# Dilated queries and keys projected token-major, and the rotary key from 64 small float32 products

### What does this kernel compute?

```python
def second_block(x, positions, ...):
    xn = rms_norm_2(h, norm_mix_g)
    proj = jnp.einsum('bsd,de->bse', xn, w_in)
    qa, ka, va, c_q, c_kv, k_rope = jnp.split(proj, cuts, axis=-1)   # 512, 512, 512, 768, 256, 32 columns

    qa = rms_norm_2(qa.reshape(b, s, 8, 64), qnorm_a_g)
    ka = rms_norm_2(ka.reshape(b, s, 8, 64), knorm_a_g)
    va = va.reshape(b, s, 8, 64)
    out_a = dilated_attention(qa, ka, va, rel_bias).reshape(b, s, 512)

    ...
    k_rope_h = jnp.broadcast_to(k_rope[:, :, None, :], (b, s, 8, 32))
    kb = jnp.concatenate([k_nope, k_rope_h], axis=-1)
    qb = rms_norm_2(qb, qnorm_b_g)
    kb = rms_norm_2(kb, knorm_b_g)
    # the last 32 channels of each head of qb and kb are rotated by the positions
    kb = jnp.concatenate([kb[..., :64], apply_rope(kb[..., 64:], positions)], axis=-1)
    out_b = causal_block_attention(qb, kb, vb).reshape(b, s, 512)
    ...
```

### What was edited?

The dilated queries and keys become token-major: their units are loaded by rows (each transfer takes half of the columns of two stored units), ScalarE evacuates both token tiles with the token's factor and squares them, VectorE sums the squares per head with two reductions, GpSimd raises the sums to the power, VectorE scales the keys, and TensorE transposes queries and keys to channels. The small products that summed the squares, the copies that spread the factors and their 8 transposes go, and so does VectorE's iteration for a square root. The rotary key's 24 float32r products of 256 columns become 64 float32 products of 32 columns (tokens stationary, 32 tokens each), with the gain multiplied into the weights by VectorE; the raw key is then rotated with tokens in the partitions, by a table transposed from the angles.

```diff
+VB_BANKS = (2, 1)
 def by_rows(u):
-    return U_GA <= u < U_WB or U_WA <= u < U_WOUT
+    return U_GA <= u < U_WB or U_WA <= u < U_WOUT or U_QA <= u < U_KR or U_KA <= u < U_VA
...
             if u == U_UK:
                 return keys_part(v)
+            if u == U_KR:
+                return v[:, u % SLOTS, D:]
...
+            def dilated_factors(part):
+
+                pool.wait_ge(sem("sa_eps"), part + 1)
+                hs = slice(8 * part, 8 * part + 8)
+                nc.gpsimd.tensor_tensor(rh2[:, :, hs], ms2[:, :, hs], half_s[:, 0:1].unsqueeze(1).broadcast_to([P, 2, 8]), ALU.pow)\
+                    .then_inc(sem("sa_fac"), 1)
...
+            def heads_evac(u0, dst, sq):
+
+                filled(u0 + 1)
+                if u0 == U_KA:
+                    for t in range(2):
+                        A(sq[:, t, :], ps[(u0 + t) % RING][:, :], ACT.Square, scale=rtok[:, 2, t:t + 1]).then_inc(sem("sa_sq"), 1)
+                for t in range(2):
+                    evac(u0 + t, dst[:, t, :], ACT.Copy, scale=rtok[:, 2, t:t + 1])
+                if u0 == U_QA:
+                    for t in range(2):
+                        act.wait_ge(sem(f"evac{(u0 + t) % RING}"), FILLS[u0 + t][(u0 + t) % RING] + 1)
+                        A(sq[:, t, :], dst[:, t, :], ACT.Square).then_inc(sem("sa_sq"), 1)
+
+            def rope_keys():
+
+                act.wait_ge(sem("kr_mm"), 1)
+                for t in range(2):
+                    src = ps[7][:, 32 * t:32 * t + 32]
+                    A(krt_sq[:, t, :], src, ACT.Square, scale=rtok[:, 2, t:t + 1], accum_out=rs[:, 16 + t:17 + t])
+                    ins = A(kraw[:, t, :], src, ACT.Copy, scale=rtok[:, 2, t:t + 1])
+                ins.then_inc(sem("krt"), 1)
+
+            def heads_keys(j):
+
+                act.wait_ge(sem("sa_turned"), 3 + j)
+                A(ka[:, 2 * j:2 * j + 2, :], two(ps[3 + j][:, :]), ACT.Copy, scale=gqk[:, 0:1]).then_inc(sem("ka_n"), 1)
...
-            heads_sq(0)
-            heads_sq(1)
             latents_hi(1)
             latents_hi(2)
+            heads_evac(U_QA, qa_tok, qa_sq)
+            rope_keys()
             act.wait_ge(sem("vb_mm"), 1)
-            evac(U_KR, vb[:, 0, :], ACT.Copy, b=(U_KR + 1) % RING)
+            evac(U_KR, vb[:, 0, :], ACT.Copy, b=VB_BANKS[0])
             ahead(U_QA + 1)
             latents_hi(3)
             filled(U_KR)
-            evac(U_KR, vb[:, 1, :], ACT.Copy, b=(U_KR + 2) % RING)
+            evac(U_KR, vb[:, 1, :], ACT.Copy, b=VB_BANKS[1])
...
+            def dilated_sums(part):
+
+                dve.wait_ge(sem("sa_sq"), 2 * part + 2)
+                sums = ms2[:, :, 8 * part:8 * part + 8]
+                link(V.reduce_sum(sums, (qa_sq, ka_sq)[part].rearrange("p s (h c) -> p s h c", c=64), AX))
+                V.tensor_scalar(sums, sums, *((1.0, 64 * EPS), (1.0 / 64, EPS))[part], ALU.mult, ALU.add).then_inc(sem("sa_eps"), 1)
+
+            def heads_queries():
+
+                for j in range(2):
+                    dve.wait_ge(sem("sa_turned"), 1 + j)
+                    V.tensor_copy(qa[:, 2 * j:2 * j + 2, :], two(ps[5 + j][:, :])).then_inc(sem("qa_n"), 1)
+
+            def heads_scaled():
+
+                dve.wait_ge(sem("sa_fac"), 2)
+                for t in range(2):
+                    evacuated(U_KA + t)
+                k4 = ka_tok.rearrange("p s (h c) -> p s h c", c=64)
+                V.tensor_tensor(k4, k4, rh2[:, :, 8:16].unsqueeze(3).broadcast_to([P, 2, HEADS, 64]), ALU.mult).then_inc(sem("ka_s"), 1)
...
+            def dilated_turned(tok, bank):
+
+                for c in range(4):
+                    for t in range(2):
+                        last = nc.tensor.transpose(ps[bank + c // 2][:, (c % 2) * T + t * P:(c % 2) * T + (t + 1) * P],
+                                                   tok[:, t, c * P:(c + 1) * P], ident)
+                    if c % 2:
+                        last.then_inc(sem("sa_turned"), 1)
+
+            def queries_ready():
+
+                for u in (U_QA, U_QA + 1):
+                    pe.wait_ge(sem(f"evac{u % RING}"), FILLS[u][u % RING] + 1)
+                dilated_turned(qa_tok, 5)
+
+            def keys_ready():
+
+                pe.wait_ge(sem("ka_s"), 1)
+                dilated_turned(ka_tok, 3)
...
-            two_tiles(U_QA, 8, between=latent_stats)
-            latent_bc()
-            two_tiles(U_QA + 1, 8)
+            token_major(U_QA, 8, beside=lambda i: latent_stats() if i == 11 else None, between=latent_bc, rows=True)
...
-            bank_free(u, u % RING)
-            for k in range(8):
-                last = mm3(ps[u % RING][:, 0:T], u % SLOTS, k * P, 8 + k, k == 0, k == 7)
+            pe.wait_ge(sem("norm_bcs"), before("bcs", "c") + 1)
+            for s in range(2):
+                for k in range(8):
+                    for e in range(0, P, 32):
+                        last = mm(ps[7][e:e + 32, 32 * s:32 * s + 32], x[:, k, s * P + e:s * P + e + 32], krw[:, k, :],
+                                  start=k == 0, stop=k == 7, skip_group_check=True)
             last.then_inc(sem("kr_mm"), 1)
             pe.wait_ge(sem("act_lo"), before("lo", "c") + 1)
             for s in range(2):
-                b = (u + 1 + s) % RING
+                b = VB_BANKS[s]
                 bank_free(u, b)
...
-            two_tiles(U_KA, 8)
-            two_tiles(U_KA + 1, 8)
-            token_major(U_VA, 8, inside=dilated_bc, beside=dilated_stats)
+            token_major(U_KA, 8, between=queries_ready, rows=True)
+            token_major(U_VA, 8, inside=keys_ready)
```

More of the change, by code:

```diff
@@ L112, in banks_of @@
     if u == U_KR:
-        return tuple(range(RING))
+        return VB_BANKS
     return (u % RING,)
@@ L197, in by_rows, with row_pair @@
 def by_rows(u):
-    return U_GA <= u < U_WB or U_WA <= u < U_WOUT
+    return U_GA <= u < U_WB or U_WA <= u < U_WOUT or U_QA <= u < U_KR or U_KA <= u < U_VA
+def row_pair(u):
+    first = U_KA if U_KA <= u < U_VA else u - u % 2
+    return first, u - first
 QUERY_STEPS = (((0, 0), (0, 1), (0, 2), (0, 3), (0, 4)),
@@ L403, in build_blocks @@
         qa, ka = view(8, 4), view(12, 4)
-        sqA, kxA = view(16, 8), view(16, 4, 512)
+        qa_sq, ka_sq = view(16, 4, 512), view(20, 4, 512)
+        ka_tok, qa_tok = view(72, 4, 512), view(76, 4, 512)
         va, vb = view(24, 4, 512), view(28, 4, 512)
@@ L414, in build_blocks @@
         krt, krt_sq = (work[:, 87 * T + a:87 * T + a + 64].rearrange("p (s c) -> p s c", s=2) for a in (128, 192))
-        krope = view(47, 1)
+        krope = work[:, 47 * T:47 * T + 128].rearrange("p (s c) -> p s c", s=2)
         ms, rh = (nt[:, 2 * i:2 * i + 2, :].rearrange("p a n -> p (a n)") for i in range(2))
+        ms2, rh2 = (v[:, 0:32].rearrange("p (s h) -> p s h", s=2) for v in (ms, rh))
         LATENTS = (3, 0, 1, 2)
@@ L421, in build_blocks @@
         cosk, sink, turnq = (view(80 + i, 1) for i in range(3))
-        kr, krs = view(84, 1), view(85, 1)
+        krw = work[:, 83 * T:84 * T].rearrange("p (k c) -> p k c", c=32)
+        turnk = view(84, 1)
+        kraw, krt_a, krt_b = (work[:, 85 * T + 64 * i:85 * T + 64 * i + 64].rearrange("p (s c) -> p s c", s=2) for i in range(3))
         ang, red = view(86, 1), view(87, 1)
@@ L444, in _ @@
                 if by_rows(u):
+                    first, half = row_pair(u)
                     for i in range(2):
                         dst = raw[:, u % SLOTS, 1024 * i:1024 * i + 1024].rearrange("p (n c) -> p n c", n=2)
-                        src = w[stored(u - u % 2 + i)].rearrange("p (n c) -> p n c", n=2)[:, :, columns(u % 2)]
+                        src = w[stored(first + i)].rearrange("p (n c) -> p n c", n=2)[:, :, columns(half)]
                         sp.dma_start(dst, src).then_inc(sem(f"raw_in{u % SLOTS}"), 16)
@@ L472, in _ @@
             pool.dma_start(sgw_s, sgw).then_inc(sem("sgw_in"), 16)
-            pool.dma_start(sgb_s, sgb).then_inc(sem("sgb_in"), 16)
+            pool.dma_start(sgb_s, sgb).then_inc(sem("sgw_in"), 16)
             def token_factors(n):
@@ L536, in _ @@
             pool.wait_ge(sem("scr_out"), 16)
-            pool.dma_start(bias[:, :, :], bass.AP(scratch.tensor, 0, [[1, P], [512, HEADS], [1, T]])).then_inc(sem("bias_in"), 16)
+            pool.dma_start(bias[:, :, :], bass.AP(scratch.tensor, 0, [[1, P], [512, HEADS], [1, T]])).then_inc(sem("scr_out"), 16)
             pool.dma_start(ang[64:96, 0, :].bitcast(I32), pos[0:1, :].broadcast_to([32, T])).then_inc(sem("p_in"), 16)
@@ L563, in rotate @@
                 pool.wait_ge(sem("q_rot"), n)
+            dilated_factors(0)
+            dilated_factors(1)
             head_factors("sk", 32, 16)
-            pool.wait_ge(sem("krt"), 1)
+            pool.wait_ge(sem("krt"), 2)
             for g in range(2):
@@ L571, in _ @@
             pool.wait_ge(sem("p_in"), 32)
-            for s in ("bias_in", "maskb_in"):
-                pool.wait_ge(sem(s), 16)
+            pool.wait_ge(sem("scr_out"), 32)
```

(58 more changed lines are left out.)

### What did one profiled run look like?

One profiled execution on the slowest core, in us unless ns is written; L12 is line 12 of the kernel. 1 busy time (PEld: TensorE's weight loads), 2 busy tenths in 40 slices (PEclk: granted clock), 3 DMA queues, 4 the chain that ended last, 5 costly groups with the idle time before them and its releaser, 6 DMA issues.

```text
span 809.6 us, 13913 instructions
## 1 busy us (share of the span) xinstructions
PE 801.1 (99%) x5972; PEld 709.1 (88%) x5972; DVE 573.8 (71%) x719; ACT 462.6 (57%) x606; POOL 102.7 (13%) x80
## 2 busy tenths in 40 slices
PE   9999999999999999999999999999999999999998
PEld 7999988788888998888888799997899988888886
DVE  6868995996666677666676687699867865555653
ACT  7679774564534674545545565456787644444442
POOL 1102780671000000000000010000430000000000
PEclk9999999999999999999999999999999999999999
DMA  9744443444553555555455554545322555555541
GB/s 325 290 157 167 163 166 133 157 158 155 170 207 114 234 178 188 179 204 191 177 205 187 181 204 166 208 157 160 134 85 98 215 172 193 208 175 189 208 156 52
DMA packets 36221, 143.05 MB, mean 177 GB/s; under 512 B 9362, under 2 KB 11426, under 8 KB 22208
## 3 DMA queue, kind: packets, MB, share of 16 engines
q1 hardware_dynamic: 34976, 138.69, 49.0%
q0 software_dynamic: 1040, 3.43, 1.2%
q10 hardware_dynamic: 144, 0.04, 0.0%
HBM read 141.08 MB, written 1.06 MB: 176 GB/s over the span
## 4 chain that ended last, share of the span: by engine, by line
PE 94%; ACT 2%; DMA 2%; DVE 1%; issue 1%; SPq 1%; POOL 0%
PE ps L1900 8%; PE ps L1901 7%; PE ps L1902 7%; PE ps L2310 7%; PE ps L2303 7%; PE ps L2215 6%; PE ps L2217 6%; PE ps L2216 6%; PE ps L1968 5%; PE ps L1971 5%; PE ps L1974 5%; PE ps L2308 4%; PE ps L2305 4%; PE ps L2076 2%; DMA raw<-w 1%; PE ps L1926 1%
## 5 line engine op out<-in xcount | busy, mean ns | idle before, releaser
L1117 DVE TENSOR_TENSOR wlo<-raw,whi 128x2048 fp32r<-128x2048 f32 (+1 forms) x128 | 291.1, 2276 | 86.9 <-ACT whi L586 85.6
L586 ACT ACTIVATE whi<-raw 128x2048 fp32r<-128x2048 f32 (+1 forms) x128 | 242.6, 1896 | 117.8 <-DMA raw<-w 117.6
L1900 PE MATMUL ps<-xx,whi 128*128 128x256 f32 x504 | 145.0, 288 | 1.0 <-issue 0.7
L1901 PE MATMUL ps<-xx,whi 128*128 128x256 f32 x504 | 142.6, 283 | 0.0
L1902 PE MATMUL ps<-xx,wlo 128*128 128x256 f32 x504 | 142.5, 283 | 0.0
L1900 PEld LDWEIGHTS ps<-xx,whi 128*128 128x128 f32 x504 | 96.6, 192 | 2.5 <-issue 1.3
L1901 PEld LDWEIGHTS ps<-xx,whi 128*128 128x128 f32 x504 | 96.6, 192 | 0.1
L1902 PEld LDWEIGHTS ps<-xx,wlo 128*128 128x128 f32 x504 | 96.6, 192 | 0.0
L2215 PE MATMUL ps<-whi,xx 128*128 128x512 f32 x216 | 84.1, 390 | 0.0
L2216 PE MATMUL ps<-whi,xx 128*128 128x512 f32 x216 | 84.1, 389 | 0.0
L2217 PE MATMUL ps<-wlo,xx 128*128 128x512 f32 x216 | 84.0, 389 | 0.0
(11 more groups left out here) (314 smaller groups left out, 1310.4 us busy)
## 6 DMA issues: line engine op xcount, KB each, us to landing
raw<-w SPq DMA_DIRECT2D x109, 1024.0 KB, 4.8
raw<-w SPq DMA_DIRECT2D x34, 512.0 KB, 4.9
raw<-w SPq DMA_DIRECT2D x8, 256.0 KB, 5.5
x<-xT SPq DMA_DIRECT2D x4, 256.0 KB, 5.5
work<-bias_scratch POOLq DMA_DIRECT2D x1, 1024.0 KB, 7.9
raw<-w SPq DMA_DIRECT2D x4, 192.0 KB, 3.3
out<-x SPq DMA_DIRECT2D x3, 256.0 KB, 2.5
raw<-w SPq DMA_DIRECT2D x3, 240.0 KB, 3.5
```

Of the source, the lines that this page charges most:

```text
L586: A(hi, full, ACT.Copy).then_inc(sem("hi_ready"), 1)
L1117: V.tensor_tensor(lo, full, hi.bitcast(F32), ALU.subtract)\
L1900: mm(out, hi, xh[:, tile, :], start=start, stop=False, skip_group_check=skip)
L1901: mm(out, hi, xl[:, tile, :], start=False, stop=False, skip_group_check=skip)
```

### What were the times without the change?

| | |
|---|---|
| time, median of 3 runs | 813.55 us (811.12 to 815.53) |
| the profiled execution | 811.38 us, span 809.6 us |
| TensorE products (PE) | busy 801.1 us, 99% |
| TensorE weight loads (PEld) | busy 709.1 us, 88% |
| VectorE (DVE) | busy 573.8 us, 71% |
| ScalarE (ACT) | busy 462.6 us, 57% |
| GpSimd (POOL) | busy 102.7 us, 13% |
| chain that ended last | PE 94%, ACT 2%, DMA 2%, DVE 1%, issue 1%, SPq 1% |
| granted TensorE clock | 9 of 10 or more in each of 40 slices, 1.00 in the stretches of the change |

### What was predicted before the run?

The prediction took TensorE to bound the kernel around the dilated keys and values: about 2.6 us less work there and a new wait of about 0.7 us made 2 us less, 811.6 us, range 808.8 to 814.8.

### Faster or slower?

Run time went up by 0.58%.

| | before | after |
|---|---|---|
| time, median of 8 runs each | 811.97 us (811.12 to 815.53) | 817.83 us (815.49 to 819.86) |
| ratio to before, 95% interval | | 1.0058 (1.0043 to 1.0073) |
| profiled execution, span | 811.38 us, 809.6 us | 818.38 us, 816.6 us |
| PE busy | 801.1 us, 99% | 801.2 us, 98% |
| DVE, ACT, POOL busy | 573.8, 462.6, 102.7 us | 570.5, 466.3, 109.4 us |

The account below looks back on a forecast made before the run.

Parts of the forecast that it names:

- The way to a slower kernel: Longer ScalarE and VectorE chains or later row-wise loads delay unit splits, stopping TensorE 7 us: 818 us; chance of slower 0.09.
- the key chain should end before TensorE reaches its transposes: Dilated keys: squares, reduction, power and scaling end before TensorE's transposes, three quarters through the values; no wait counted.
- The wait for a bank: Keys' second token tile needs bank 1, which ScalarE frees 0.5 to 1 us late: a wait of about 0.7 us.
- The work on TensorE: Around dilated keys and values: 5.39 us removed, 2.82 us added, so about 2.6 us less on the path.
- the rotary key: Its 24 products, 2.88 us, go; 64 float32 products of 32 columns, about 0.76 us, come.
- eight transposes: The 8 transposes of spread factors, 1.03 us, go; 16 of the same size, 2.06 us, come.
- a group of sums: Two groups of 64 products that sum squares are removed from TensorE, 0.74 us each.
- the projections: Same columns either way, half as many products of twice the width: counted as nothing.
- VectorE's time buys nothing: Around dilated keys and values TensorE is busy all 23.50 us, VectorE 22.17, so VectorE savings gain nothing by themselves.
- TensorE's savings count in full: TensorE bounds the kernel there, so only its own work, about 2.6 us less, and any new wait count.

### Why was the prediction wrong?

The forecast was a gain of 2 us, under half a per cent, to 811.6 us. The time rose by 0.58%, about 4.7 us, to 817.83 us, outside the range of 808.8 to 814.8 us. The way to a slower kernel that the forecast named (longer chains through ScalarE and VectorE, or later loads, 818 us) is in part right in its first cause, but it was given as unlikely and with delayed splits as the means, and the chain that did it went through GpSimd. That its 818 us is nearly the measured time is luck.

**The main cause.** TensorE waited 3.14 us for the dilated keys, because the chain that scales them goes through a power on GpSimd that takes 3.80 us for 16 elements in each partition; and after that idle time TensorE ran at 1.2 GHz for some 3.5 us, which cost another 1.6 us. (These are figures of the profiled execution; in three of the eight executions the clock did not fall, and they took 815.49 to 816.74 us against 817.54 to 819.86 for the others.) With a multiplication in place of that one power (the keys' factor left out) the ratio to the kernel before went from 1.0058 to 0.9999, and the part of the trace from the first dilated values' product to the first product of the heads from 17.03 to 12.74 us. With products put in so that TensorE was busy through the same wait, that part was 15.41 us: so in the traces the clock alone cost 1.6 us (the ratio, 1.0043 in place of 1.0058, gives 1.2 us, with intervals that overlap). Wait and clock together are 4.7 us; the other new waits, 2.4 us for a bank and 0.2 for the latents' sums, were about paid for by the work that TensorE saved.

**The step that failed: "the key chain should end before TensorE reaches its transposes".** This chain (squares, sums per head, power, scaling of the keys) was asserted to be in time and not summed. The squares were ready at about 551 us, but VectorE's reduction stood behind the rotary operations and a split of 2.29 us in its order, and began at 554.05; then 1.21 us of reduction, 0.17 for the scaling, 3.80 us of power, 1.23 us to scale the keys: 560.6 us, while TensorE was there at 557.5. The Trainium skill, "DVE: scalar operands, raw-bit mode, write accounting and state across instructions", section 5, calls VectorE's queue one in-order queue, and the trace agrees: ready squares waited 2.9 us behind rotary operations and a split. In the kernel before, GpSimd's power had taken no place on this path at all, since VectorE did the root by an iteration of 11 small operations from 551.85 to 554.3, 2.4 us in all. To move it to GpSimd saved VectorE work and lengthened the path. The power was the only link of the chain that a run took away. The 2.9 us that the squares waited is nearly as long as TensorE's wait, and no run put the reduction ahead of the split, so how much that order alone would give back is not shown.

**The clock was missing from the prediction.** A wait of 3 us was not foreseen, and so neither was what follows it. The granted clock read 1.00 up to the wait and 0.50 behind it. By the Trainium skill, "TensorE: Matmul & The Clock Gate", part 1, a clock gate takes an idle TensorE down to 1.2 GHz; the profiled execution agrees, and with TensorE busy through the wait the clock stayed at 2.4 GHz. But the changed kernel kept a mean granted clock of 1.000 in three of eight executions.

**The wait for a bank was right in kind and too small.** I forecast 0.7 us at the keys' second token tile; it was 0.85 us there, and 1.52 us more at the second attention's values, for the same bank, as ScalarE's first evacuation of the queries stood behind passes over latents that VectorE had scaled only behind a split: it began at 533.26 us, about 3 us after TensorE was done with the queries. With ScalarE evacuating first both were gone, a wait of 1.37 us for the low part of the values' first unit stood in their place, and the ratio was 1.0031 in place of 1.0058. From the statistics of the second block's norm to the first dilated values' product it was 46.16 us in the changed kernel and 44.58 with that order, and 44.60 in the kernel before.

**The work on TensorE was about right in sum.** I forecast 2.6 us less. From the statistics of the block's norm to the first product of the heads the time grew by 4.80 us with 5.72 us of new waits and 1.6 us of half clock in it, so the work fell by about 2.5 us. An estimate from the starts of products, where each gap is 0.1 to 0.2 us longer than the idle time that the trace gives for it, comes to about 3 us. Inside the sum the rotary key was mis-sized, 1.23 us for 0.76, since such a float32 product leaves two records in the trace and I read records as products. I took durations, which include the pipeline, where the path counts from start to start: eight transposes, removed or new, are 0.79 us at full clock and not 1.03, and a group of sums 0.66 and not 0.74. And the projections, which I counted as nothing, gave a little: a unit has 48 products 0.12 us apart before and 24 products 0.23 us apart after.

**That VectorE's time buys nothing, and that TensorE's savings count in full, was wrong.** VectorE was busy 22.17 of 23.50 us around the keys and values, and ended the low part of the values' first unit 0.06 us before TensorE began on it. TensorE showed no wait, but it had no slack either: most of what it saved ahead of that product turned into a wait for VectorE. With the rotary key alone changed, TensorE's work fell by 1.65 us and a wait of 1.26 us appeared; the ratio was 0.9993 with an interval on both sides of 1. With VectorE's split put ahead of its operations on the rotary angles the wait was gone and the way from those statistics to the heads 1.25 us shorter, though the times could not show it. And with the cheap multiplication and ScalarE evacuating first put together into the full change, that way was 1.0 us shorter than before (ratio 0.9986) and not by all of the work saved, again with 1.36 us of wait for that split.

**The token-major form is not the cause.** Token-major products and loads by rows are not slower by themselves: both queries' units took 12.4 us in the changed kernel (517.80 to 530.16, with the statistics and their copies in it) and 12.5 before, and the full change with a multiplication in place of the keys' power ran at the time of the kernel before.

### What carries over to other kernels?

A TensorE without waits can still have no slack: before counting a saving on it, look at each operand that it reads behind the saving, and at when the other engine finished it; here 0.06 us apart in the timeline. Where a change lengthens a chain across engines, add it up in the order of each engine's own queue, with every operation's own duration from the trace, and take none for cheap because it is small. A wait of TensorE of 3 us can cost more than itself: here the slower clock came, by the mean granted clock, in five of eight executions and took 1.6 us in the profiled one, and it belongs in the sum with a chance of its own.

### What did the hardware show that I had not expected?

- GpSimd's power with 16 elements in each partition took 3.80 us, and 2.92 us for the queries; a multiplication of the same shape took 1.11 us, and the power of 4 elements 1.02 us. Why the keys' power takes longer than the queries', by the same 0.88 us in each of three traces that have both, is not shown.
- After the 3.1 us without products, products ran at a granted clock of 0.50 for some 3.5 us in the changed kernel, and for some 5.8 us in the one in which ScalarE evacuates first, after a wait as long (3.15 us). The waits of 1.52 and 0.85 us left it at 1.00. In three of eight executions of the first kernel and two of twelve of the second the mean granted clock stayed at 1.000, and these took less time than all the others of their kernel.
- 64 float32 products of 32 columns, each four in turn to different column groups of 32, took 1.23 us, 19 ns each, where 24 float32r products of 256 columns took 2.88 us. No run shows what the column groups have in this.
